# Modulation products in plain float32, in four column groups, and a new order of the front

**Profile.** One profiled execution on the slowest core, in us unless ns is written; L12 is line 12 of the kernel. 1 busy time (PEld: TensorE's weight loads), 2 busy tenths in 40 slices (PEclk: granted clock), 3 DMA queues, 4 the chain that ended last, 5 costly groups with the idle time before them and its releaser, 6 DMA issues.

```text
span 2519.2 us, 31969 instructions
## 1 busy us (share of the span) xinstructions
PE 2165.5 (86%) x10568; PEld 1176.5 (47%) x10568; DVE 1841.5 (73%) x5138; ACT 1052.7 (42%) x3011; POOL 917.7 (36%) x902
## 2 busy tenths in 40 slices
PE   7889997788989789898989998998879997777777
PEld 4545453343434344454445457977755542232222
DVE  5566777877777797878787878955556676777674
ACT  5344453433343355545434444623333443444343
POOL 0033343333333445554343433621223333333332
PEclk9899999999999999999999999999989999999999
DMA  9599999999999999999999996700469999999997
GB/s 369 212 421 414 421 392 420 415 417 418 409 413 419 418 404 418 415 414 406 388 381 398 372 404 235 279 19 2 153 281 411 410 419 421 421 419 418 416 415 302
DMA packets 140882, 918.21 MB, mean 364 GB/s; under 512 B 16080, under 2 KB 16240, under 8 KB 41520
## 3 DMA queue, kind: packets, MB, share of 16 engines
q0 software_dynamic: 111696, 810.17, 78.5%
q1 hardware_dynamic: 29024, 106.06, 11.2%
HBM read 915.11 MB, written 1.06 MB: 364 GB/s over the span
## 4 chain that ended last, share of the span: by engine, by line
PE 22%; DMA 20%; DVE 11%; issue 5%; ACT 3%; POOL 2%; POOLq 0%; DVEq 0%
DMA buf<-in_experts,buf 20%; PE pY L2618 12%; DVE buf L1680 4%; PE pY L2377 3%; POOL lo L2175 2%; PE pS L2377 1%; PE pG L2377 1%; PE pS L2352 1%; ACT buf L872 1%; ACT buf L892 1%; DVE buf L1493 1%; PE pY L2320 0%; PE pY L2322 0%; PE pY L2321 0%; ACT L716 0%
## 5 line engine op out<-in xcount | busy, mean ns | idle before, releaser
L2618 PE MATMUL pY<-buf 128*128 128x512 f32 x3072 | 1465.6, 613 | 279.7 <-ACT buf L892 277.0
L2155 POOL DMA_INDIRECT buf<-in_experts,buf x768 | 750.0, 977 | 1267.3 <-PE pY L2618 1198.4
L2618 PEld LDWEIGHTS pY<-buf 128*128 128x128 f32 x3072 | 549.9, 191 | 1099.1 <-ACT buf L892 638.2
L1680 DVE SCALAR_TENSOR_TENSOR buf<-pG,buf 128x1024 f32<-128x1024 f32 x384 | 469.1, 1222 | 234.6 <-DMA buf<-in_experts,buf 230.2
L1680 DVE SCALAR_TENSOR_TENSOR buf<-pS,buf 128x1024 f32<-128x1024 f32 x384 | 468.3, 1221 | 232.4 <-DMA buf<-in_experts,buf 227.2
L886 ACT ACTIVATE buf<-buf 128x1 f32<-128x1 f32 x768 | 154.7, 201 | 972.6 <-DVE buf L1680 971.5
L872 ACT ACTIVATE buf<-ident,buf 128x128 f32<-128x128 f32 x768 | 296.9, 387 | 0.0
L892 ACT ACTIVATE buf<-buf 128x128 f32<-128x128 f32 x768 | 296.8, 386 | 0.1
L2175 POOL TENSOR_TENSOR lo<-raw,hi 128x1024 fp32r<-128x1024 f32 x32 | 76.1, 2393 | 110.0 <-ACT hi L744 110.0
L2320 PE MATMUL pY<-h_hi,hi 128*128 128x256 f32 x352 | 108.2, 307 | 8.8 <-DVE h_lo L1325 6.9
L2322 PE MATMUL pY<-h_hi,lo 128*128 128x256 f32 x352 | 100.6, 286 | 0.0
(11 more groups left out here) (396 smaller groups left out, 2468.1 us busy)
## 6 DMA issues: line engine op xcount, KB each, us to landing
raw<-in_blocks SPq DMA_DIRECT2D x72, 512.0 KB, 6.8
buf<-in_mod_tiles SPq DMA_DIRECT2D x30, 512.0 KB, 5.4
g<-in_mod_tiles SPq DMA_DIRECT2D x26, 512.0 KB, 7.9
buf<-in_experts,buf POOLq DMA_INDIRECT x768, 10.2
raw<-in_mod_wT SPq DMA_DIRECT2D x20, 512.0 KB, 7.5
buf<-in_mod_wT SPq DMA_DIRECT2D x20, 512.0 KB, 8.1
parts<-in_blocks SPq DMA_DIRECT2D x6, 1024.0 KB, 8.4
parts<-in_blocks SPq DMA_DIRECT2D x2, 2048.0 KB, 12.7
```

Of the source, the lines that this page charges most:

```text
L1680: v.scalar_tensor_tensor(x, h_tok[NT * i // NPICK], 1.0, x, ALU.mult, ALU.mult, accum_out=dots[:, i:i + 1]).then_inc(dotted, 1)
L2155: g_.indirect_dma_start(rows_uv[n % ROW_RING].rearrange("p a d -> p (a d)"), None, table, bass.IndirectOffsetOnAxis(expert[:, i:i + 1].bit ...
L2618: mm = t_.matmul(pY[:, 2 * r + hf, :], diags[:, i % DIAG_RING], rows_uv[n % ROW_RING][:, 1, GRP * hf:GRP * hf + GRP], start=(k == 0), stop ...
```

**Starting point.**

| what | value |
|---|---|
| median of 3 runs | 2522.64 us (2516.92 to 2526.14) |
| profiled execution, its own time | 2521.05 us |
| its span | 2519.2 us |
| busy in the span | PE 86%, DVE 73%, ACT 42%, POOL 36% |
| `raw<-in_mod_wT`, `buf<-in_mod_wT` | 20 transfers each, 512 KB each |
| moved by the DMA engines from 0 to 125 us | 36.45 MB |
| first expert row read by VectorE | at 129.76 us |
| transfers of `in_ctxT`, `in_pool_wT`, `in_xT`, `in_keysT` | 1024 KB each; `in_window` 2 of 1024 KB |

**Task.**

```python
# layer 0, cut to what the front computes
mx = split(silu(c)     @ mod_w[0] + mod_b[0], 6)      # latents
mc = split(silu(c_ctx) @ mod_w[0] + mod_b[0], 6)      # context
ac = rmsnorm(hc, norm1_g[0]) * (1 + mc[1]) + mc[0]
hc = hc + mc[2] * pool_mixer(ac, pool_w, pool_scale)  # (window mean - token) -> 256x256 per group
h  = rmsnorm(hc, norm2_g[0]) * (1 + mc[4]) + mc[3]    # feeds peer(): queries = h @ wq,
                                                      # scores with keys, top 16, expert rows
```

**Change tried.** No tile is split any more (`FRONT_SPLIT` is empty for every group): TensorE multiplies the float32 tile straight from its slot with a float32 operand of 32 columns. The four products of two tiles go to four column groups, that is to four sets of 32 output partitions, and two groups of 512 columns (a "section" of 1024) share one PSUM bank through separate rows. The row copy takes the whole bank, the turning matmul sums all column groups, five times instead of ten. A slot is loaded again once its products are done. Products stand between the parts of projection and windows; the squares of the second norm are folded on VectorE from eight chunks to two. The latents and their windows are loaded behind the queries' first quads, and the keys and broadcast rows are issued at other points.

```diff
@@ SyncE
+            def tile_read(c):
+                if c in split_slot:
+                    sp.wait_ge(mod_lo, splits_to(c))
+                else:
+                    sp.wait_ge(mod_done, products_to(c))
             def adaln_weights(n0, n1):
                 for c in range(MOD_RING * n0, MOD_RING * n1):
                     if n0:
-                        sp.wait_ge(mod_lo, c - MOD_RING + 1)
+                        tile_read(c - MOD_RING)
...
-            adaln_weights(2, 3)
-            sp.dma_start(res[0], a["xT"]).then_inc(tokens_in[1], 16)
-            adaln_weights(3, 4)
-            sp.dma_start(window[:, 0:8, :], a["window"][:, 0:8, :]).then_inc(window_in[1], 16)
-            adaln_weights(4, FRONT_GRP * RING // MOD_RING)
+            adaln_weights(2, FRONT_GRP * RING // MOD_RING)
...
                 query_quad(6, 4, mod_in[6])
                 query_quad(10, 8, mod_in[7])
+                sp.dma_start(res[0], a["xT"]).then_inc(tokens_in[1], 16)
+                sp.dma_start(window[:, 0:8, :], a["window"][:, 0:8, :]).then_inc(window_in[1], 16)
@@ ScalarE
-            mod_rows(1)
             norm_root(0)
             mod_parts(3)
-            mod_rows(2, 3)
+            mod_rows(1)
+            to_sbuf(0, 0)
             mod_parts(4)
-            to_sbuf(0, 0, 1, 2, 3)
+            to_sbuf(0, 1, 2, 3)
...
@@ VectorE
+            def fold_squares():
+                ve.wait_ge(front_sq, 2)
+                link(v.tensor_tensor(norm_sq[1][:, 0:4], norm_sq[1][:, 0:4], norm_sq[1][:, 4:8], ALU.add))
+                v.tensor_tensor(norm_sq[1][:, 0:2], norm_sq[1][:, 0:2], norm_sq[1][:, 2:4], ALU.add).then_inc(squares, 1)
...
+            v.tensor_copy(c_full[:, 0, :, 0:2], cs)
+            v.tensor_copy(c_full[:, 1, :, 4:6], cs).then_inc(c_lo, 1)
@@ GpSimd
+            pool.wait_ge(z_mm, 4)
+            pool.wait_ge(mod_in[5], 16 * (FRONT_GRP * RING // MOD_RING))
+            keys_of(0)
+            pool.wait_ge(q_first_in, 16)
             for b in range(2):
                 pool.dma_start(c_rows[:, b], a["c_row"][b:b + 1, :].to_broadcast([P, D])).then_inc(c_rows_in, 16)
...
-            pool.wait_ge(chunks_ready, 8)
-            keys_of(0)
@@ TensorE
+            def products(m):
+                n, g = divmod(m, 2)
+                cols = [q for *_, q in group_products(m)]
+                if n >= 2 and g == 0:
+                    pe.wait_ge(row_ready, n - 1)
+                for k, (j, c, part, q) in enumerate(group_products(m)):
+                    tile = RING * m + j
+                    start, stop = g == 0 and q not in cols[:k], g == 1 and q not in cols[k + 1:]
+                    out = pS[n % 2][32 * q:32 * q + 32, :]
+                    if part is None:
+                        if c == 0:
+                            pe.wait_ge(mod_in[tile % MOD_RING], 16 * (tile // MOD_RING + 1))
+                        mm = t_.matmul(out, c_full[:, g, 2 * j + c, :], mod_slot(tile % MOD_RING)[:, c, :], start=start, stop=stop, skip_group_check=True)
...
-            products(0, 1)
+            products(0)
+            products(1)
             to_channels(0)
             norm(0)
             products(2)
+            products(3)
             to_channels(1)
-            products(3)
-            to_channels(2, 3)
             pe.wait_ge(pool_w_in, 16)
-            for w in range(4):
-                pe.wait_ge(chunks_ready, w + 1)
-                pool_project(w)
+            projected(0, 1)
             products(4)
+            projected(2, 3)
+            products(5)
             pe.wait_ge(window_in[0], 16)
-            for w in range(4):
-                pool_window(1, w, w)
+            windowed(0, 1)
+            to_channels(2)
+            windowed(2)
+            products(6)
+            windowed(3)
+            products(7)
+            norm(1)
+            to_channels(3)
+            products(8)
+            products(9)
             to_channels(4)
-            products(5)
-            to_channels(5)
-            products(6, 7)
-            to_channels(6, 7)
-            norm(1)
-            products(8, 9)
-            to_channels(8, 9)
```

More of the change, by code:

```diff
@@ L56 @@
 FRONT_GRP = 10
+FRONT_SPLIT = [()] * FRONT_GRP
 MOD_TILES = (26, 30)
@@ L184, in build @@
         pool_w = region(8, (4 * 4, P))
-        row = [region(52 + 2 * i, (GRP,))[0:4] for i in range(2)]
-        both_parts = region(50, (2,))[0:4]
-        c_parts = h_hi[:, 0, 0:4 * NC].rearrange("p (c b) -> p c b", b=4)
+        row = [region(52 + 2 * i, (GRP,)) for i in range(2)]
+        c_full = region(50, (2, NC, 32))
+        row_sums = region(56, (4,))
+        row_pairs = region(57, (4, 2, 2))
+        c_parts = h_hi[:, 0:2, :].rearrange("p g (c q) -> p g c q", c=NC)
         norm_sq = [sq, sq, x_pool, region(16, (NC, T))]
-        norm_hn = [hn, hn, x_pool, region(16, (NC, T))]
+        norm_hn = [hn, region(32, (NC, T)), x_pool, region(16, (NC, T))]
         norm_out = [nrm, parts[:, 0:NC * T].rearrange("p (c t) -> p c t", c=NC), x_pool, region(8, (NC, T))]
@@ L413, in build @@
         squares = sem("squares")
+        front_sq = sem("front_sq")
         squares_folded = sem("squares_folded")
@@ L449, in build, with splits_to, products_to @@
         h_tok = [x[:, :, :].rearrange("p a b -> p (a b)") for x in (pG_pair, pS_pair)]
+        split_tiles = [RING * m + j for m in range(FRONT_GRP) for j in FRONT_SPLIT[m]]
+        split_slot = {c: k % RING for k, c in enumerate(split_tiles)}
+        def splits_to(c):
+            return sum(t <= c for t in split_tiles)
+        def products_to(c):
+            return MOD_RING + c + 1
         def mod_slot(j):
@@ L641, in first_queries @@
                 for j in range(RING):
-                    sp.wait_ge(mod_lo, (FRONT_GRP - 2) * RING + j + 1)
+                    tile_read((FRONT_GRP - 2) * RING + j)
                     query_block(2 + j, j)
@@ L918, in sparse_peer @@
                     if g == 0 and i == X_NORM["square"]:
+                        act.wait_ge(tokens_in[1], 16)
                         norm(2, res[0], lambda: act.wait_ge(block_done, RING + NQ))
@@ L952, in mod_parts, with mod_rows @@
             def mod_parts(*groups):
-                for c in (RING * m + j for m in groups for j in range(RING)):
+                for c in (RING * m + j for m in groups for j in FRONT_SPLIT[m]):
                     act.wait_ge(mod_in[c % MOD_RING], 16 * (c // MOD_RING + 1))
[L956 to L964, removed]
+                    if splits_to(c) > RING:
+                        act.wait_ge(mod_done, products_to(split_tiles[splits_to(c) - 1 - RING]))
+                    s.copy(hi[split_slot[c]][:, :, :].rearrange("p c e -> p (c e)"), mod_slot(c % MOD_RING).rearrange("p c e -> p (c e)")).then_inc(mod_hi, 1)
+            def mod_rows(*sections):
+                for n in sections:
+                    act.wait_ge(mod_done, products_to(2 * RING * (n + 1) - 1))
+                    s.copy(row[n % 2], pS[n % 2]).then_inc(row_ready, 1)
             def to_sbuf(k, *groups):
@@ L970, in to_sbuf @@
                     s.copy(z_tok[1 - k][:, w].rearrange("p r c -> p (r c)"), pY[:, w, :]).then_inc(z_sb, 1)
-            act.wait_ge(silu_done, 1)
-            cs = small[:, 128:128 + 2 * NC].rearrange("p (c b) -> p c b", b=2)
-            s.copy(c_parts[:, :, 0:2], cs).then_inc(c_hi, 1)
+            act.wait_ge(c_lo, 1)
+            s.copy(c_parts, c_full).then_inc(c_hi, 1)
             mod_parts(0, 1)
@@ L979, in _ @@
             mod_parts(2)
-            mod_rows(1)
             norm_root(0)
             mod_parts(3)
-            mod_rows(2, 3)
+            mod_rows(1)
+            to_sbuf(0, 0)
             mod_parts(4)
-            to_sbuf(0, 0, 1, 2, 3)
+            to_sbuf(0, 1, 2, 3)
             mod_parts(5)
-            mod_rows(4)
+            mod_rows(2)
             mod_parts(6)
-            mod_rows(5)
-            mod_parts(7)
-            mod_rows(6)
             for f in range(2):
                 act.wait_ge(res_ready, f + 1)
[L994 to L997, removed]
+                s.activation(norm_sq[1][:, 4 * f:4 * f + 4], res[1][:, 4 * f:4 * f + 4], ACT.Square).then_inc(front_sq, 1)
+            mod_parts(7)
+            mod_rows(3)
             norm_root(1)
-            mod_parts(9)
-            mod_rows(8, 9)
+            mod_parts(8, 9)
+            mod_rows(4)
             sparse_peer(0, 0, h_x)
@@ L1207, in _ @@
             v.memset(mark[:, 13:14], 0.0).then_inc(lo_ready, RING)
+            link(v.memset(c_full, 0.0))
             def mods_add(L, c0, c1, cols):
@@ L1222, in front_mods @@
             def front_mods(k, s0, s1):
-                ve.wait_ge(mods_T, 8 * s1)
-                mods_add(0, s0 * NC, s1 * NC, pG[0][:, 16 * s0:16 * s1])
+                ve.wait_ge(mods_T, 4 * s1)
+                for n in range(s0, s1):
+                    ins = v.tensor_tensor(mods[:, 0, NC * n:NC * n + NC].rearrange("p (h q) b -> p h q b", h=2),
```

(108 more changed lines are left out.)

**Forecast.** Transfers were to bound the front: 58 us from near 3, plus 5, start queries 34 us earlier; early keys make 38, clock loss takes about 3. Gain 34 to 35 us, so 2488 us, range 2475 to 2504.

**After the run.** Faster: a run takes 1.0% less time than it did.

The changed kernel takes 2494.22 us (median of 4 runs, 2490.77 to 2500.79) against 2521.72 us of the kernel before (4 runs, 2516.92 to 2526.14): 27.5 us less. The ratio is 0.9899, with a 95% interval from 0.9877 to 0.9922. Timed again beside other kernels it took 2494.60 us (4 runs), ratio 0.9886 (0.9870 to 0.9903). The profiled execution whose trace is read here is the slowest of the first four, 2500.79 us.

A forecast was written before the change was run, and what follows sets the result against it.

The forecast's parts named there:

- The price of a plain product: In the front, a plain float32 product of 512 columns was to cost some 0.45 us, 36 us for 80 if serial.
- The prediction's way of being slower: In the front, no group overlap and half clock: 68 us of products, later transfers colliding with gathers, 2535 us; chance 0.03.
- The overlap of the column groups: In the front, the 80 products in four column groups were to overlap and take at most 20 us.
- Transfers over at 62 us and queries from 67: In the front, 24.1 MB at 413 GB/s end at 62 us; 5 us later queries start, 34 us earlier than before.
- The clock: TensorE in the front was to lose some clock in pauses, about 3 us off the gain.
- The keys, 3.9 us: Before the scores, loading the keys early was to save 3.9 us, raising the gain from 34 to 38 us.
- a bound of 37 us: The 36.45 MB moved before 125 us need 88 us at 413 GB/s, so at most 37 us could be gained.

**Why the prediction was right in direction and range, and where its steps failed.**

The forecast was 2488 us, within 2475 to 2504; measured were 2494.2, so 27.5 us gained of the 34 to 35 forecast.

**Main cause.** A weight tile is now done with after its transfer and some 0.5 us of TensorE, with no other engine between, so slots come free sooner and the transfers pause little. By 150 us the transfer engines had moved 46.74 MB before and 58.83 MB after. The 12.1 MB more are 29 us at 415 GB/s. Most of the rest of the kernel reads expert rows at about that rate (377 to 419 GB/s from 300 to 1500 us and 412 to 417 from 1900 us on; between them, at 158 and 206 GB/s, transfers are not the limit), and the lead is carried along: at 1000 us it is 10.5 MB in the first trace of the changed kernel and 12.5 MB in the second, 25 and 30 us, and these two executions were 20 and 33 us shorter than the profiled one of the kernel before. Both halves of the change are needed. Direct products in one column group alone, which take 7.05 us for 8 instead of 1.92, gave 2528.6 us. Four column groups with the two parts still written and waited for gave 2525.0 us, with 23 us of TensorE waiting for the low part. Either one loses all of the gain: they took 34 and 30 us more than the changed kernel.

**The price of a plain product, one step wrong by two.** The prediction took 32 matmul records for 32 products and reckoned 0.45 us for 512 columns, 36 us for 80 in a row. A plain float32 product leaves two records: 8 products took 7.05 us in one column group, 0.88 each, and the 80 took 72.7 us. The prediction's way of being slower, no overlap and half clock, was priced at 68 us of products and 2535 us. Without overlap the products take 72.7 us already at a granted clock of 0.97 (mean up to 125 us), and that alone made the kernel 6 us slower than before, 2528.6 us. The Trainium skill, "FP8 and Floating Point Precision", section TensorE Precision Notes, says that true FP32 takes four passes through the array; this case agrees, 0.88 us against a spacing of 0.23 us for the rounded form before. This miss did not reach the forecast because the next step missed the other way.

**The overlap of the column groups: it came, but twice as strong as forecast.** It was read from a line of the later mixer, 64-column products on alternating halves at 0.028 us a record instead of 0.056, a ratio that the count of records doesn't touch. The prediction went from 36 us in a row to 20, a factor of 1.8. Four groups gave 7.05/1.92, 3.7 times. At full clock and without waits ten groups take 19.2 us, so the forecast of 20 us came out by luck: half the price and half the overlap cancelled. With the true price and a factor of 1.8 the products would have taken some 40 us (an estimate, 72.7/1.8). In the trace they were busy for 26.7 us (14.1 and 12.6 us), above the 20 at most, as part of them ran at half clock or was spread out by waits for tiles. The Trainium skill, "TensorE: Matmul & The Clock Gate", section Measured speedup vs the span model, gives 2.38 times for three column tiles with 512 columns; these runs show the same kind of gain for four.

**Transfers over at 62 us and queries from 67: wrong by 5.5 us, the largest miss.** Queries started at 72.47, and TensorE still waited for a weight tile until 68.2 us. This is the step that failed. The sum took the slots to be free whenever a transfer could start, but products stand in TensorE's fixed order with norm, projections and windows. SyncE's timeline of the changed kernel (start us, time in issuing) has the last 12 tiles waiting for slots:

```profile
46.32 1.75 SPq L602 DMA_DIRECT2D buf<-in_mod_wT  x4
54.45 2.38 SPq L602 DMA_DIRECT2D raw<-in_mod_wT  x4
58.23 2.02 SPq L602 DMA_DIRECT2D buf<-in_mod_wT  x4
```

Over the whole front its loads of weight tiles waited 38.6 us for products. The products that free these last slots start at 45.23, 53.35 and 57.13 us, behind projections and windows. Between 45 and 75 us the trace shows the transfers fall to 22 GB/s for some 2 us; over these 30 us they moved 10.68 MB, 1.7 MB less than 413 GB/s gives, 4 us:

```profile
GB/s 421 410 410 311 366 377 322 399 426 393 355 98 22 22 98 328 366 371 262 218 377 393 421 410 415 426 426 421 410 421 426 410 410 431 415 442 382 448 382 404
```

**The clock: foreseen as 3 us, and more of it seen.** After pauses TensorE ran at the lower of its two levels, 1.2 GHz. The context's norm took 6.77 us at a granted clock of 0.53 after a pause of 1.9 us. In the kernel before it took 3.72 us at 1.00, where the pause ahead of it was 0.2 us:

```profile
19.23 3.72 PE L2246 MATMUL pG<-buf,cols 128*128 128x256 f32 x16 [0.18 <-ACT buf L978]
```

The first half of the projection took 6.74 us at 0.54, the second half 3.72. After the pause of 2.26 us, which was the wait for the folded squares, a group of products took 3.57 us instead of 1.92, and the first two query blocks took 8.83 us against 7.15 before. Together that is some 9 us of TensorE's time over full clock (an estimate, 3.0 + 3.0 + 1.6 + 1.7). The kernel before had such stretches too, its second norm with 6.50 us for one, and what they cost the end of either kernel isn't shown.

**The keys, 3.9 us: the wait went, the gain didn't stay.** The scores wait for them no more, but slower query blocks took 1.7 us of it back, and the first gather, issued 31.0 us earlier, brought its row only 28.9 us earlier. With the keys, rows, latents and windows all loaded at their old places the kernel took 2495.7 us, 1.1 to 1.5 more and within the spread. So adding the keys' wait to the gain failed as well. A likely reason, not separated by a run, is what the prediction used only as a bound of 37 us: the transfers that must come before the gathers, now together with the pauses still left in the front.

**The new order of pooling steps** was not priced by itself. With TensorE's old order put back, direct products kept, the queries start 3.3 us later and the kernel takes 2494.2 us, no difference that could be measured.

Open: why first gathers that come 3 to 5 us later leave the end so nearly unchanged, both with TensorE's old order and with the loads at their old places. With TensorE's old order the deficit of 0.9 MB at 150 us is gone at 300 us (119.39 against 119.19 MB), but the traces of one kernel differ by as much (121.06 MB in its second). Products of the parts in four column groups were not tried.

**What to carry to other kernels.**

When operands stream through a ring of slots, look at what must happen before a slot is loaded again: each engine that touches the tile adds its own queue, and a tile waits behind whatever stands ahead of it there, so that engines fast enough on average can still hold the ring up. Count the passes of a product from a stretch with a known number of products before pricing it, and price narrow products (few stationary columns) in several column groups, here 3.7 times. And where a later stage is bound by transfers, measure a change ahead of it by the bytes moved at a fixed time rather than by waits removed.

**What the runs showed of the hardware.**

A float32 product of 128x32 with 512 columns costs 0.88 us in one column group and 0.24 us in four (1.92/8), near the 0.23 us of the rounded form in one group. So at this shape float32 in four groups costs TensorE about what one rounded product in one group costs, and saves the split; the rounded form in four groups was not run. A 1 MB load that landed after 14.2 us before took 24.2 us behind the other loads of the queries, and the first gathered row was read 8.9 us after its gather was issued instead of 6.7.
